# Order of the filter layers, the adaLN blocks and the S5 input loads at the start of a hybrid S5/Hyena block

### What does this kernel compute?

```python
h = jnp.sin(f1_freq * (feats @ f1_w + f1_b))            # implicit Hyena filter, layer 1
h = jnp.sin(f2_freq * (h @ f2_w + f2_b))                # layer 2
h = (h @ f3_w).reshape(n, 2, HY_WIDTH)                  # layer 3: the taps
window = jnp.exp(-t[:, None, None] * jnp.abs(hy_decay)[None])
taps = h * window                                       # then their spectrum, by rfft

shift_mix, scale_mix, ... = jnp.split(silu(c) @ w_ada + b_ada, 6)      # adaLN, the same for c_ctx
h_c = rms_norm(ctx, norm_mix) * (1 + cscale_mix) + cshift_mix
h_x = rms_norm(x, norm_mix) * (1 + scale_mix) + shift_mix
u_c = h_c @ w_in[:, :S5_WIDTH]                          # S5 input of the context
p_x = h_x @ w_in                                        # S5 input, Hyena input, gates
...                                                     # S5 scan, long convolution, merge, FFN
```

### What was edited?

- TensorE runs the filter's second layer ahead of adaLN block 0, and the four `taps` steps come one per adaLN block, with the sums of the context's squares after block 4; ScalarE's and VectorE's orders follow.
- Spectrum stage 0 has no adaLN block with it, stage st (1 to 7) has block 4 + st. Blocks 12 to 15 run on TensorE behind k-outer steps 0 to 3, and VectorE's and ScalarE's work on tile 0 goes ahead of the last spectrum fold.
- The loads are reordered: filter inputs, blocks 0 to 4, context, x, blocks 5 to 10, weights 0, block 11. Weights 1 and 2 and blocks 12 to 15 are loaded behind the last fold (weights 1 shares memory with the moved `kf_odd`).
- Each of the 16 loads of `U8` waits for a count of finished weight units of its own: the first eight one per unit, the second eight two per unit.

```diff
@@ -134,7 +134,7 @@
     kfs = [at(f"kf_st{j}", 40 + 4 * j, [P, 2, 512]) for j in range(2)]
-    kf_odd = [at(f"kf_odd{j}", 4 + 2 * j, [P, 512]) for j in range(2)]
+    kf_odd = [at(f"kf_odd{j}", 8 + 2 * j, [P, 512]) for j in range(2)]
     win = [[at(f"window{j}{c}", (62, 40)[j] + 2 * c, [P, 512]) for c in range(4)] for j in range(2)]
@@ -364,25 +364,30 @@
             sp.dma_start(vecs[:, :], vecs_d).then_inc(s_vec, 16)
-            ada_mix(0)
             sp.dma_start(hyb[:, :], hyb_d).then_inc(s_dec, 16)
...
             sp.dma_start(f3w[:, :], f3w_d).then_inc(s_f3w, 16)
-            ada_mix(1)
-            x_in(0)
-            x_in(1)
-            ada_mix(2)
-            x_in(2)
-            x_in(3)
+            for c in range(3):
+                ada_mix(c)
             tab_in(1)
...
             ada_mix(3)
+            ada_mix(4)
+            sp.dma_start(c_raw[:, :, :], ctx_d).then_inc(s_ctx, 16)
+            for g in range(4):
+                x_in(g)
             tab_in(0)
-            for c in range(4, 13):
+            for c in range(5, 11):
                 ada_mix(c)
             sp.wait_ge(s_squ, 2 * KT)
-            for c in range(13, 16):
-                weights(c - 13)
+            weights(0)
+            ada_mix(11)
+            sp.wait_ge(kf_free, 8)
+            weights(1)
+            ada_mix(12)
+            weights(2)
+            ada_mix(13)
+            for c in range(14, KT):
                 ada_mix(c)
@@ -437,7 +442,6 @@
             pool.dma_start(postab[:, :, :], postab_d).then_inc(s_pos, 16)
-            pool.dma_start(c_raw[:, :, :], ctx_d).then_inc(s_ctx, 16)
@@ -479,6 +483,7 @@
                     r = GROUP * (CH - 1 - j)
+                    pool.wait_ge(w_used, 2 * U_H + 2 + j // 2 if half else 2 * U_K + 1 + j)
                     pool.dma_start(U8[r:r + GROUP, 32 * half:32 * half + 32, :],
@@ -623,55 +628,54 @@
+            filter_sin(0)
             act.wait_ge(s_dec, 32)
             act.activation(decay[:, :], decay[:, :], ACT.Abs).then_inc(s_absd, 1)
-            filter_sin(0)
             act.wait_ge(s_absd, 1)
             windows(0)
-            ada_rows(0)
             filter_sin(1)
             windows(1)
-            for k in range(4):
-                square(k)
+            ada_rows(0)
             ada_rows(1)
-            for k in range(4, 8):
-                square(k)
             windows(2)
-            for k in range(8, KT):
-                square(k)
             ada_rows(2)
...
             windows(3)
-            for c in range(4, 7):
-                ada_rows(c)
+            ada_rows(4)
+            for k in range(KT):
+                square(k)
             for st in range(8):
-                if st < 4:
-                    for k in range(KT + 4 * st, KT + 4 * st + 4):
+                if 1 <= st < 5:
+                    for k in range(KT + 4 * st - 4, KT + 4 * st):
                         square(k)
-                if st == 3:
+                if st == 4:
                     act.wait_ge(s_squ, 2 * KT)
...
                     act.activation(ssr[:, SEQ:SEQ + CTX], ps[5][:, 0:CTX], ACT.Copy).then_inc(s_row, 1)
-                ada_rows(7 + st)
-                if st == 4:
+                if st:
+                    ada_rows(4 + st)
+                if st == 5:
                     act.wait_ge(s_var, 1)
                     act.activation(rt6[:, 2, :], rt6[:, 1, :], ACT.Sqrt).then_inc(s_sqrt, 1)
-                if st == 5:
+                if st == 6:
                     act.wait_ge(s_rsp, 1)
...
                     act.activation(rs_c[:, :], ps[4][:, 0:CTX], ACT.Copy).then_inc(s_rs, 1)
-                if st >= 6:
-                    h_hi_tile(st - 6)
-                    hc_hi_tile(st - 6)
+                if st == 7:
+                    h_hi_tile(0)
+                    hc_hi_tile(0)
+                    split_hi(0)
             act.wait_ge(kf_free, 8)
-            for n in range(3):
-                split_hi(n)
             for k in range(KT):
-                if k < KT - 2:
-                    h_hi_tile(k + 2)
-                    hc_hi_tile(k + 2)
                 if k == 0:
-                    ada_rows(15)
+                    split_hi(1)
+                if k < KT - 1:
+                    h_hi_tile(k + 1)
+                    hc_hi_tile(k + 1)
+                if k == 0:
+                    split_hi(2)
+                if k < 4:
+                    ada_rows(12 + k)
                 if k >= 2 and k % 2 == 0:
@@ -1073,24 +1077,28 @@
             taps(1)
+            taps(2)
             mix_coefficients(2)
+            taps(3)
             mix_coefficients(3)
-            taps(2)
             mix_coefficients(4)
-            taps(3)
-            mix_coefficients(5)
             a, b, c, e, r = (rt6[:, j, :] for j in range(5))
             for st in range(8):
-                if st < 4:
-                    for k in range(4 * st, 4 * st + 4):
+                if 1 <= st < 5:
+                    for k in range(4 * st - 4, 4 * st):
                         position(k)
-                if st == 4:
+                if st == 5:
                     dve.wait_ge(s_ss, 1)
...
                     dve.reciprocal(b, a).then_inc(s_var, 1)
+                if st == 7:
+                    dve.wait_ge(s_rs, 2)
+                    block(0)
+                    split_lo(0)
                 filter_fold(st)
-                mix_coefficients(6 + st)
-                if st == 4:
+                if st >= 2:
+                    mix_coefficients(3 + st)
+                if st == 5:
                     dve.wait_ge(s_sqrt, 1)
@@ -1099,17 +1107,15 @@
                         ts(dg[:, j, :], ident[:, :], rt6[:, 4, j:j + 1], None, MUL).then_inc(s_dg, 1)
-                if st == 6:
-                    dve.wait_ge(s_rs, 2)
-                if st >= 6:
-                    block(st - 6)
-            for n in range(3):
-                split_lo(n)
             for k in range(KT):
-                if k < 2:
-                    mix_coefficients(14 + k)
-                if k < KT - 2:
-                    block(k + 2)
+                if k < 5:
+                    mix_coefficients(11 + k)
+                if k == 0:
+                    split_lo(1)
+                if k < KT - 1:
+                    block(k + 1)
+                if k == 0:
+                    split_lo(2)
                 if k >= 2 and k % 2 == 0:
@@ -1695,45 +1701,42 @@
             mm(ps[0][0:HID, :], f1w[:, :], feats[:, :], start=True, stop=True).then_inc(s_h1p, 1)
+            pe.wait_ge(s_h1, 1)
+            mm(ps[0][0:HID, :], f2w[:, :], fh[2][:, :], start=True, stop=True).then_inc(s_h1p, 1)
             pe.wait_ge(s_pz, 1)
...
             ada_mix(0)
-            pe.wait_ge(s_h1, 1)
-            mm(ps[0][0:HID, :], f2w[:, :], fh[2][:, :], start=True, stop=True).then_inc(s_h1p, 1)
+            taps(0)
+            mix_columns(0)
             ada_mix(1)
-            taps(0)
-            for k in range(8):
-                sums(k)
-            mix_columns(0)
             mix_columns(1)
             taps(1)
-            for k in range(8, KT):
-                sums(k)
             ada_mix(2)
-            ada_mix(3)
             taps(2)
             mix_columns(2)
+            ada_mix(3)
+            taps(3)
             mix_columns(3)
             ada_mix(4)
-            taps(3)
             mix_columns(4)
-            ada_mix(5)
-            mix_columns(5)
-            ada_mix(6)
+            for k in range(KT):
+                sums(k)
             pe.wait_ge(s_tap, 4)
             for st in range(8):
-                if st == 4:
+                if st == 5:
                     pe.wait_ge(s_row, 1)
...
                 spectrum_of_filter(st)
-                mix_columns(6 + st)
-                if st < 4:
-                    for k in range(KT + 4 * st, KT + 4 * st + 4):
+                if st >= 2:
+                    mix_columns(3 + st)
+                if 1 <= st < 5:
+                    for k in range(KT + 4 * st - 4, KT + 4 * st):
                         sums(k)
-                ada_mix(7 + st)
-                if st == 5:
+                if st:
+                    ada_mix(4 + st)
+                if st == 6:
                     for j in range(6):
@@ -1759,11 +1762,11 @@
             for k in range(KT):
-                if k < 2:
-                    mix_columns(14 + k)
+                if k < 5:
+                    mix_columns(11 + k)
                 units_by_k(k)
-                if k == 0:
-                    ada_mix(15)
+                if k < 4:
+                    ada_mix(12 + k)
```

### What does the profiler show before the change?

One profiled execution on the slowest core, in us unless ns is written; L12 is line 12 of the kernel. 1 busy time (PEld: TensorE's weight loads), 2 busy tenths in 40 slices (PEclk: granted clock), 3 DMA queues, 4 the chain that ended last, 5 costly groups with the idle time before them and its releaser, 6 DMA issues.

```text
span 2964.5 us, 33640 instructions
## 1 busy us (share of the span) xinstructions
PE 2894.2 (98%) x14204; PEld 2380.2 (80%) x14204; DVE 1501.6 (51%) x2044; ACT 834.8 (28%) x1220; POOL 191.7 (6%) x337
## 2 busy tenths in 40 slices
PE   6999999999999999999999999999999999999997
PEld 2587888888888888787878888888888888888886
DVE  5645665985553777877765423222232223323245
ACT  4331433224442522221232222222222222222221
POOL 0000000001233001111000000000000000000000
PEclk9999999999999999999999999999999999999998
DMA  9644232334446438876536523333333333332333
GB/s 408 275 112 103 98 101 98 121 124 130 131 143 195 172 128 275 297 286 239 185 113 203 167 87 98 103 97 100 88 103 100 93 100 88 104 100 93 95 93 110
DMA packets 122744, 426.54 MB, mean 144 GB/s; under 512 B 15985, under 2 KB 16241, under 8 KB 119266
## 3 DMA queue, kind: packets, MB, share of 16 engines
q1 hardware_dynamic: 84082, 300.87, 31.6%
q0 software_dynamic: 32752, 111.99, 11.5%
q10 hardware_dynamic: 5760, 11.54, 1.0%
HBM read 396.12 MB, written 28.18 MB: 143 GB/s over the span
## 4 chain that ended last, share of the span: by engine, by line
PE 90%; DMA 5%; DVE 3%; ACT 1%; issue 1%; SPq 0%; ACTq 0%; DVEq 0%
PE ps L1784 26%; PE ps L1786 26%; PE ps L1785 26%; DMA ada_mix<-in_w_ac 2%; PE ps L1754 2%; DMA hw_raw<-in_w_in 1%; PE ps L1865 1%; PE ps L1828 1%; PE ps L1801 1%; DMA hw_raw<-in_w_glu 1%; PE ps L1755 1%; PE ps L1692 1%; PE ps L1671 1%; DMA hw_raw<-in_w_out 1%; PE ps L1802 1%
## 5 line engine op out<-in xcount | busy, mean ns | idle before, releaser
L964 DVE TENSOR_TENSOR hw_lo<-hw_raw,hw_hi 128x1024 fp32r<-128x1024 f32 (+2 forms) x512 | 583.6, 1141 | 1251.8 <-ACT hw_hi L577 1250.0
L577 ACT ACTIVATE hw_hi<-hw_raw 128x1024 fp32r<-128x1024 f32 (+2 forms) x512 | 507.9, 993 | 1557.1 <-DMA hw_raw<-in_w_fi 576.6
L1784 PE MATMUL ps<-h_hi,hw_hi 128*128 128x512 f32 x2272 | 889.4, 391 | 0.0
L1786 PE MATMUL ps<-h_hi,hw_lo 128*128 128x512 f32 x2272 | 884.7, 389 | 0.0
L1785 PE MATMUL ps<-h_lo,hw_hi 128*128 128x512 f32 x2272 | 883.9, 389 | 0.0
L1786 PEld LDWEIGHTS ps<-h_hi,hw_lo 128*128 128x128 f32 x2272 | 426.4, 188 | 89.5
L1785 PEld LDWEIGHTS ps<-h_lo,hw_hi 128*128 128x128 f32 x2272 | 426.8, 188 | 87.3
L1784 PEld LDWEIGHTS ps<-h_hi,hw_hi 128*128 128x128 f32 x2272 | 426.8, 188 | 87.2 <-issue 0.4
L1784 PE MATMUL ps<-act_hi,hw_hi 128*128 128x512 f32 x704 | 274.0, 389 | 0.0
L1786 PE MATMUL ps<-act_hi,hw_lo 128*128 128x512 f32 x704 | 273.9, 389 | 0.0
L1785 PE MATMUL ps<-act_lo,hw_hi 128*128 128x512 f32 x704 | 273.9, 389 | 0.0
(11 more groups left out here) (313 smaller groups left out, 2881.2 us busy)
## 6 DMA issues: line engine op xcount, KB each, us to landing
hw_raw<-in_w_fi SPq DMA_DIRECT2D x176, 512.0 KB, 3.5
hw_raw<-in_w_in SPq DMA_DIRECT2D x128, 512.0 KB, 3.7
ada1m<-in_w_ar POOLq DMA_DIRECT2D x128, 512.0 KB, 5.1
ada_mix<-in_w_ac SPq DMA_DIRECT2D x16, 2048.0 KB, 13.1
hw_raw<-in_w_fo SPq DMA_DIRECT2D x64, 384.0 KB, 3.1
hw_raw<-in_w_fo SPq DMA_DIRECT2D x64, 320.0 KB, 2.9
hw_raw<-in_w_glu SPq DMA_DIRECT2D x32, 512.0 KB, 4.7
hw_raw<-in_w_out SPq DMA_DIRECT2D x32, 512.0 KB, 4.5
```

The lines of the kernel that those rows point to most:

```text
L577: act.activation(hw_hi[slot(n)][:, 0:width(n)], hw_raw[slot(n)][:, 0:width(n)], ACT.Copy).then_inc(w_hi, 1)
L964: tt(hw_lo[s][:, 0:w], hw_raw[s][:, 0:w], hw_hi[s][:, 0:w].bitcast(F32), SUB).then_inc(w_lo, 1)
L1784: mm(out, wh(k), xh[:, k0 + k, :], start=first and k == 0, stop=False)
L1786: ins = mm(out, wl(k), xh[:, k0 + k, :], start=False, stop=last and k == nk - 1)
```

### What were the times without the change?

| what | value |
|---|---|
| time, median of 3 runs | 2972.44 us (2970.39 to 2975.62) |
| profiled execution: its time, its span | 2966.34 us, 2964.5 us |
| granted TensorE clock over the span | 0.99 |
| TensorE busy, share of the span | 2894.2 us, 98% |
| VectorE, ScalarE, GpSimd busy | 1501.6, 834.8, 191.7 us |
| memory traffic over the span | 424.3 MB (396.12 read, 28.18 written), 143 GB/s |
| memory traffic from 50 to 100 us | 426 GB/s, DMA engines busy share 1.01 |
| load of one adaLN block, issue to landing | median 13.1 us |
| k-outer step 0 on TensorE | 121.61 to 127.5 us, clock 0.66 from 120 to 125 us |

### Faster or slower?

About level: a run takes 0.4% less time than it did.

The changed kernel takes 2959.18 us (median of 6 runs, 2957.07 to 2960.69), the kernel before 2970.27 us beside it (6 runs). The ratio is 0.996 with a 95% interval of 0.9947 to 0.9973: 11 us faster, where 17 were forecast. The time lies in the range of 2944 to 2967 us.

What follows compares the result with a forecast made beforehand. The prediction took the memory rate, 430 GB/s, as the bound up to about 115 us and TensorE behind that, apart from holes from late weights. Its terms, 20 - 12.5 + 9.5 = 17 us, gave 2955 us, range 2944 to 2967.

Steps and rivals of the forecast that it cites:

- 20 us earlier: Start of k-outer step 0: near 101 us instead of 121.61, 20 us earlier, from fewer loads and a shorter wait.
- 12.5 us back: Inside the k-outer steps: 12 to 13 us lost to three moved blocks, the wait for block 12 and a lower clock.
- the wait in front of step 0: At the last spectrum fold: tile 0 and its weights, ready earlier, close most of a 3.5 us TensorE wait.
- The other part of the 20 us, 17 us: Loads ahead of step 0: three blocks and two weight slices fewer, 7.3 MB, 17 us at 430 GB/s.
- The three further blocks: Blocks 12, 13 and 14 inside the k-outer steps: their matmuls, 1.73 us each, and their columns cost 7 us.
- The wait for block 12: Behind k-outer step 0: block 12 loads late, TensorE waits 4 to 5 us and restarts slower, 1 us more.
- What the spread was forecast to give: U8 loads spread out: waits of 3.5 and 2.9 us and some slow clock go, 9 to 10 us gained.
- the strongest case against the gain: K-outer and Hyena steps: late blocks 12 to 15 and queued tables cost 20 us, 2975 us; within 0.2% 0.12, slower 0.06.

### Why was the prediction right in direction and too high in size?

**The cause of the gain.** The 11 us come from spreading the loads of the chunked S5 input over the weight units; the new order of filter, blocks and loads adds nothing that can be told. The kernel before with that one line added ran at a ratio of 0.9962 (0.9949 to 0.9974); the changed kernel without that line at 1.0007 (0.9996 to 1.0018); the whole change at 0.996.

**What the new order was forecast to give: 20 us earlier, 12.5 us back, 7.5 us net. This is the step that failed.** Its net effect is zero in the time (1.0007), and in the traces the units behind the k-outer steps start at 192.82 us before and at 193.22 us after; in a second profile of the changed kernel they start at 198.90. Both of its terms were off:

- The k-outer steps started 14.5 us earlier and not 20. The forecast held that putting the work on tile 0 and its weights ahead of the last fold (VectorE's copy of the last spectrum out of PSUM) closes the wait in front of step 0. It made one: the wait was 3.5 us and became 5.6. The order of each engine was read for itself. On ScalarE tile 0 stands behind the rows of block 11, which TensorE finishes last of all, at 100.88 us; on VectorE the last fold stands behind tile 0; so the fold, with its data ready at 98.66 us, ends at 106.4. With ScalarE's rows of block 11 put behind tile 0 the wait was 1.5 us.
- The other part of the 20 us, 17 us, came near by luck. The forecast took the memory rate as the bound up to 115 us and counted three blocks and two weight slices fewer, 7.3 MB or 17 us; the last spectrum stage did start 16 us earlier, at 95.06 and not 111.00 us. But before the change all 16 blocks, and not 15, are loaded ahead of step 0, so four go: 49.1 MB had moved by 121.6 us, and 39.1 MB by 106.4, which at 427 GB/s is 23 us. And in the spectrum stages the traces show TensorE as what bound them: before the change it was busy in all of the time from 70 to 110 us and waited for no load behind 62.4 us, and it needed 46.7 us from the first stage to the last before and 46.5 after. What moved is the first stage, from 64.30 to 48.56 us. Ahead of it stand five blocks instead of seven, the filter's layers in a new order and the loads in another; which of these gave how much no run separates.
- Given back were 14.9 us and not 12.5: the k-outer steps took 71.2 us before (121.61 to 192.82) and 86.1 after (107.1 to 193.22). The three further blocks inside them cost 9.1 us and not 7, as each also waits 0.5 to 0.9 us for ScalarE's copy of its rows, which the sum left out. The wait for block 12 was 3.2 us and not 4 to 5. Step 0 took 6.6 us at a granted clock of 0.50 (1.2 GHz) up to 110 us; it had taken 5.9 before, so this is 0.7 us and not 1. The other 1.9 us lie in steps 1 to 15, at 4.30 us each and not 4.17 without their blocks; with the spread alone they took 4.25 in the old order, so most of this is a difference between profiles, and its cause is open.

**The late fold and the late block 12 are what ate much of the earlier start.** With both mended (ScalarE copies block 11's rows behind tile 0 and the first weights, and block 12's load is issued ahead of the wait for the last fold, so that the DMA engines do not stand idle from 98 to 106 us) the kernel ran at 0.9938 (0.9926 to 0.995), 6.8 us below the changed kernel beside it, and the stretch from the last spectrum stage's start to the other four units took 92.2 us where it took 98.2 and 100.7. With only ScalarE's order mended the kernel ran at 0.9962 and the stretch took 97.1 us, with only block 12 loaded earlier 0.9961 and 94.6 us. So in the traces the two savings roughly add up; in the time neither alone can be told, but each has an interval of 4 us to either side, and whether one alone gains nothing stays open. The traces do show how each took from the other: while block 12 is loaded behind the fold, an earlier step 0 only waits longer for it (3.8 us and a granted clock of 0.65 around it), and while the fold is late, an early block 12 leaves the wait of 5.6 us in front of step 0.

**What the spread was forecast to give: 9.5 us.** Right in mechanism and nearly in size. The forecast took 3.5 and 2.9 us of waits and some 3 to 4 us of slow clock; alone the spread measured 0.9962 of 2967.75, 11.3 us (7.7 to 15.1). Between the profiles before and after, the waits gave 6.4 us and the rest of the same stretch, mostly clock, 4.8. The mechanism is that the DMA engines were fully busy at 130 to 139 GB/s during the two bursts of eight loads, and weight loads then took up to 13.0 us instead of at most 6.1.

**The sum.** Forecast were 20 - 12.5 + 9.5 = 17 us; measured, term by term, 14.5 - 14.9 + 11.3 = 10.9 us. The time lay in the range because the spread was nearly worth what it was said to be; the other half of the forecast gain did not exist.

**Waits in the k-outer steps for blocks 13 to 15**, which the strongest case against the gain had at 5 us each, did not come: each block behind the twelfth cost its matmuls, its columns and 0.5 us for its rows. The second half of the spread loads does stand in front of the S5 tables in GpSimd's queue; VectorE waited 5.1 us for a table in the changed kernel, and TensorE not at all.

### What carries over to other kernels?

Where work is pulled ahead of a wait, follow the chain over all engines: what one engine does earlier may itself stand behind the last thing another engine delivers, and then everything behind it becomes late, the loads first. A load that a late release holds back must be judged with the release: here neither mending alone could be told in the time, and both together gave 6.8 us. Before bytes are counted as the bound, look whether TensorE waits for a load in that stretch at all: full DMA engines beside a TensorE that never waits do not show it. And a burst of loads in short runs, quick to issue here (eight in 5.0 us), can be dear for whoever shares the DMA engines; spreading it over the compute that surrounds it took one line and gave the whole gain.

### What did the runs show of the hardware?

- The DMA engines can be full at a third of the rate: busy share 1.04 to 1.06 at 130 to 139 GB/s while the chunked input is read, against 1.02 at 430 GB/s with the adaLN blocks. Each of those loads moves runs of 384 bytes into 16 partitions. The Trainium skill, "DMA: Bandwidth & Descriptors", section "Specifications", asks for at least 512 B a transfer for full rate; this trace agrees in direction. No run here changed the size of the runs or the number of partitions, so which of the two makes these loads slow is open.
- A load from another queue suffers from such a burst: weight loads issued by SyncE took 11.1 and 13.0 us beside loads issued by GpSimd. The Trainium skill, the same page, section "Queues, rings and completion order", says that each DMA engine takes turns between its queues packet by packet; the 11.1 and 13.0 us fit that, as the busy share of 1.04 to 1.06 is the mean over all 16 engines of the core, which left the weight loads none that was free.
- After 5.6 us without matmuls TensorE's granted clock was 0.50, the level of 1.2 GHz, from 106 to 110 us. How it came back differed between two profiles of the same kernel: block 12's matmuls took 1.9 us in one and 2.9 us in the other after waits of 3.2 and 3.5 us.
- The start itself varies: in six profiles with the new order the last spectrum stage starts between 95.1 and 98.7 us, and in the two profiles of one and the same kernel at 95.06 and 98.18. A gain of 2 or 3 us in this stretch can be read only from one event to another inside one trace.
